# Two-block transformer on one core: the first two weight units in quarters, constants on a second queue, and no products over zero blocks of pooling and mask

### Which function is being tuned?

```python
def pool_layer(x, mem, ...):
    proj = rmsnorm(x, norm_mix) @ w_in                       # 1024 -> 1024
    u_pool, q_mem = proj[..., :768], proj[..., 768:]
    # group g of 4: trailing mean over (2, 4, 8, 16)[g] positions, minus u itself
    pooled = multiscale_pool(u_pool).reshape(b, s, 4, 192)
    grouped = jnp.einsum("bsgc,gcd->bsgd", pooled, w_group).reshape(b, s, 768) * scale
    mem_out = memory_attention(q_mem, *memory_kv(mem, mem_norm, w_mem_kv))
    x = x + jnp.concatenate([grouped, mem_out], axis=-1) @ w_out
    return x + swiglu(rmsnorm(x, norm_ffn), w_gu, w_down)

def stick_breaking_attention(q, k, v):                       # 12 heads of 64, blocks of 128 queries
    for i in range(s // 128):
        z = einsum("bhqd,bhkd->bhqk", qb, kb) * scale        # keys 0 .. end of the block
        mask = spos[None, :] < tpos[:, None]
        log_not = jnp.where(mask, log_sigmoid(-z), 0.0)
        later = lax.cumsum(log_not, axis=3, reverse=True) - log_not
        wts = jnp.where(mask, jnp.exp(log_sigmoid(z) + later), 0.0)
        outs.append(einsum("bhqk,bhkd->bhqd", wts, vb))
```

### What does the change do?

Loading: `ident` and the gamma rows are issued by ScalarE's queue and not by SyncE's. Splitting: unit 1 of `in` is split in four parts of 512 columns, as unit 0 was. TensorE: the pieces of units 0 and 1 are ordered hi by hi, lo by hi, hi by lo, with a wait of its own ahead of each input, where a piece waited for its lo part before its first product; the flips of the second half of x come after the fourth piece of unit 0 and not after the second. Filler: products of 512, 512 and 128 columns and later one of 512, where there were three and two of 512. Pooling: three products a channel group, of 128, 128 and 16 columns, where there were 256 and 128. Mask: the product that opens a bank covers the two diagonal blocks (256 columns in two pieces of 128) and no longer the middle block of zeros; the score product of keys 0 is done as two of 128 columns, where it was one of 256.

```diff
@@ -153,8 +153,8 @@
         sbE = over("sbE", 2 * 2 * 384)
         sbL = over("sbL", 2 * 2 * 384)
         sbW = over("sbW", 2 * 2 * 384)
-        sb_neg_r = place("sb_neg_r", 384, f32r, at=cur["at"])
-        cur["at"] += 384
+        sb_neg_r = place("sb_neg_r", 2 * P, f32r, at=cur["at"])
+        cur["at"] += 2 * P
         memPB = over("memPB", 4 * 512)
 
         cur["at"] = r1
@@ -233,7 +233,7 @@
             return t[:, (u % NRAW) * UNIT:(u % NRAW + 1) * UNIT]
 
         sb_tri, sb_ones = sbc[:, 0:P], sbc[:, P:2 * P]
-        sb_neg = sbc[:, 640:1024]
+        sb_neg = sbc[:, 512:1024].rearrange("p (z n) -> p z n", z=2)[:, :, P:2 * P]
 
 
         ssq, var, t1, t2 = tiny[:, 0:4], tiny[:, 4:6], tiny[:, 6:8], tiny[:, 208:210]
@@ -309,8 +309,6 @@
                              A["in"][0:P, :].rearrange("p (k n) -> p k n", k=2)[:, :, 512 * nb:512 * nb + 512])\
                     .then_inc(sem_, 16)
             x_half(0)
-            sp.dma_start(ident[:, :], A["ident"]).then_inc(s_cst, 16)
-            sp.dma_start(gamrow[0:NGROW, :], A["gamma_rows"]).then_inc(s_cst, 16)
             in_half(0, s_inl)
             in_half(1, s_raw[0])
 
@@ -398,6 +396,8 @@
         def _(act):
             A_ = nc.scalar.activation
             chain = [0]
+            act.dma_start(ident[:, :], A["ident"]).then_inc(s_cst, 16)
+            act.dma_start(gamrow[0:NGROW, :], A["gamma_rows"]).then_inc(s_cst, 16)
 
             def link(ins):
 
@@ -495,11 +495,13 @@
             k_x, k_m = SET["a_mix"], SET["mem"]
             to_a, to_m = [(GCOL["a_norm_mix"], a_hi)], [(GCOL["mem_norm"], m_hi)]
 
-            def part_hi(n):
-
-                if n % 2 == 0:
+            def part_hi(n, us=0):
+
+                if us:
+                    act.wait_ge(s_raw[1], 16)
+                elif n % 2 == 0:
                     act.wait_ge(*((s_raw[0], 16) if n else (s_inl, 16)))
-                v = slice(FIRST_PARTS[n], FIRST_PARTS[n] + 512)
+                v = slice(UNIT * us + FIRST_PARTS[n], UNIT * us + FIRST_PARTS[n] + 512)
                 A_(w_hi[:, v], raw[:, v], ACT.Copy).then_inc(s_hi if n == 3 else s_inh, 1)
             transposed_hi(k_x, to_a, (0,))
             part_hi(0)
@@ -507,7 +509,8 @@
             transposed_hi(k_x, to_a, (1,))
             part_hi(2)
             part_hi(3)
-            split_hi(U0["in"] + 1)
+            for n in range(4):
+                part_hi(n, 1)
             transposed_hi(k_x, to_a, (2, 3))
             split_hi(U0["in"] + 2)
             act.wait_ge(s_xl, 16)
@@ -642,7 +645,7 @@
             empty_group(G0["q"], both(qB, D, 0), "b_mix")
             act.preload_act_table_set("natural_log_exp_and_others")
             act.wait_ge(s_sbc, 16)
-            A_(sb_neg_r[:, :], sb_neg, ACT.Copy).then_inc(s_neg, 1)
+            A_(sb_neg_r[:, :].rearrange("p (z n) -> p z n", z=2), sb_neg, ACT.Copy).then_inc(s_neg, 1)
             q_copy(6, ch(qTB, 0, 2), 4, HD ** -0.5)
             act.wait_ge(s_mm, U0["q"] + 4)
             empty_group(G0["q"] + 1, both(qB, D, 512), "b_mix")
@@ -1000,10 +1003,10 @@
             k_x, k_m = SET["a_mix"], SET["mem"]
             to_a, to_m = [(GCOL["a_norm_mix"], a_hi, a_lo)], [(GCOL["mem_norm"], m_hi, m_lo)]
 
-            def part_lo(n):
-
-                dve.wait_ge(*((s_hi, 1) if n == 3 else (s_inh, n + 1)))
-                v = slice(FIRST_PARTS[n], FIRST_PARTS[n] + 512)
+            def part_lo(n, us=0):
+
+                dve.wait_ge(*((s_hi, us + 1) if n == 3 else (s_inh, 3 * us + n + 1)))
+                v = slice(UNIT * us + FIRST_PARTS[n], UNIT * us + FIRST_PARTS[n] + 512)
                 V.tensor_tensor(w_lo[:, v], raw[:, v], w_hi[:, v].bitcast(fp32), ALU.subtract)\
                     .then_inc(s_lo if n == 3 else s_ino, 1)
             transposed_lo(k_x, to_a, (0,))
@@ -1012,7 +1015,8 @@
             transposed_lo(k_x, to_a, (1,))
             part_lo(2)
             part_lo(3)
-            split_lo(U0["in"] + 1)
+            for n in range(4):
+                part_lo(n, 1)
             transposed_lo(k_x, to_a, (2, 3))
             split_lo(U0["in"] + 2)
             inverse_rms("a_mix").then_inc(s_rst, 1)
@@ -1585,17 +1589,17 @@
 
             MH, AH, HH = (m_hi, m_lo), (a_hi, a_lo), (h_hi, h_lo)
 
-            def warm_up(n):
-
-                for _k in range(n):
-                    MM(bank(7), pc[:, 0:P], pc[:, :], start=True, stop=True)
+            def warm_up(*cols):
+
+                for n in cols:
+                    MM(bank(7, 0, n), pc[:, 0:P], pc[:, 0:n], start=True, stop=True)
             pe.wait_ge(s_dve, 3)
-            warm_up(3)
+            warm_up(512, 512, 128)
             pe.wait_ge(s_cst, 32)
             nc.tensor.transpose(bank(0, 0, NGROW), gamrow[0:NGROW, :], ident[0:NGROW, 0:NGROW]).then_inc(s_gamT, 1)
             pe.wait_ge(s_xl, 16)
             flips(lambda T: tok(x_sb, D, T), (0, 1))
-            warm_up(2)
+            warm_up(512)
             pe.wait_ge(s_gam, 1)
 
             def mem_flip(r):
@@ -1608,20 +1612,32 @@
 
                 return mult_pieces(U0["in"] + j, [(2 * j + k, 2 * PAIR[G0["in"] + nb], 512, D * k + 512 * nb)], AH, 0, KC - 1,
                                    need=in_need)
-            for n in range(4):
-                pe.wait_ge(*((s_lo, 1) if n == 3 else (s_ino, n + 1)))
-                ins = in_piece(0, n // 2, n % 2)
-                if n == 3:
-                    ins.then_inc(s_mm, 1)
-                if n == 1:
-                    pe.wait_ge(s_x, 16)
-                    flips(lambda T: tok(x_sb, D, T), (2, 3))
-            pe.wait_ge(s_lo, 2)
-            in_piece(1, 0, 0)
-            in_piece(1, 0, 1)
-            in_piece(1, 1, 0)
+
+            def first_piece(us, n):
+
+                c, b = 2 * us + n % 2, 2 * PAIR[G0["in"] + n // 2]
+                cols = slice(FIRST_PARTS[n], FIRST_PARTS[n] + 512)
+                hi, lo = ring(w_hi, us)[:, cols], ring(w_lo, us)[:, cols]
+                pe.wait_ge(s_nhi, 4 * SET["a_mix"] + us + 1)
+                pe.wait_ge(*((s_hi, us + 1) if n == 3 else (s_inh, 3 * us + n + 1)))
+                for T in range(2):
+                    MM(bank(b + T), chT(a_hi, c, T), hi, start=c == 0, stop=False)
+                in_need(c)
+                for T in range(2):
+                    MM(bank(b + T), chT(a_lo, c, T), hi, start=False, stop=False)
+                pe.wait_ge(*((s_lo, us + 1) if n == 3 else (s_ino, 3 * us + n + 1)))
+                for T in range(2):
+                    ins = MM(bank(b + T), chT(a_hi, c, T), lo, start=False, stop=False)
+                return ins
+            for n in range(3):
+                first_piece(0, n)
+            first_piece(0, 3).then_inc(s_mm, 1)
+            pe.wait_ge(s_x, 16)
+            flips(lambda T: tok(x_sb, D, T), (2, 3))
+            for n in range(3):
+                first_piece(1, n)
             mem_flip(0)
-            in_piece(1, 1, 1).then_inc(s_mm, 1)
+            first_piece(1, 3).then_inc(s_mm, 1)
             pe.wait_ge(s_lo, 3)
             in_piece(2, 0, 0)
             in_piece(2, 0, 1)
@@ -1642,10 +1658,10 @@
             for r in range(4):
                 for c in (2 * r, 2 * r + 1):
                     o = S * (c % 2)
-                    for T in range(2):
+                    for n, (T, lo, hi) in enumerate(POOLED):
                         m0 = 1024 * T + S * (c // 2)
-                        ins = MM(ps[0:96, 4 + r, o + P * T:o + S], tok(projA, D, T)[:, 96 * c:96 * c + 96],
-                                 poolM[:, m0 + P * T:m0 + S], start=(T == 0), stop=(T == 1))
+                        ins = MM(ps[0:96, 4 + r, o + lo:o + hi], tok(projA, D, T)[:, 96 * c:96 * c + 96],
+                                 poolM[:, m0 + lo:m0 + hi], start=(n == 0), stop=(n == 2), skip_group_check=True)
                 ins.then_inc(s_pool, 1)
 
             def memory_piece(n):
@@ -1838,11 +1854,16 @@
                     pe.wait_ge(s_wt, p - 2)
                 banks = [SB_BANK[p % 3] + e for e in range(2)]
                 for e in range(2):
-                    MM(bank(banks[e], 0, 384), ident_r[:, :], sb_neg_r[:, :], start=True, stop=False,
+                    MM(bank(banks[e], 0, 512).rearrange("p (z n) -> p z n", z=2)[:, :, 0:P], ident_r[:, :],
+                       sb_neg_r[:, :].rearrange("p (z n) -> p z n", z=2), start=True, stop=False,
                        skip_group_check=True)
                 for e in range(2):
                     r = slice(64 * e, 64 * e + 64)
-                    MM(bank(banks[e], 0, 256), kTB[r, c:c + P], qTB[r, c:c + S], start=False, stop=False,
+                    MM(bank(banks[e], 0, P), kTB[r, c:c + P], qTB[r, c:c + P], start=False, stop=False,
+                       skip_group_check=True)
+                for e in range(2):
+                    r = slice(64 * e, 64 * e + 64)
+                    MM(bank(banks[e], P, S), kTB[r, c:c + P], qTB[r, c + P:c + S], start=False, stop=False,
                        skip_group_check=True)
```

(1 more changed line is left out.)

### What does the profiler show before the change?

One profiled execution on the slowest core, in us unless ns is written; L12 is line 12 of the kernel. 1 busy time (PEld: TensorE's weight loads), 2 busy tenths in 40 slices (PEclk: granted clock), 3 DMA queues, 4 the chain that ended last, 5 costly groups with the idle time before them and its releaser, 6 DMA issues.

```text
span 985.5 us, 12391 instructions
## 1 busy us (share of the span) xinstructions
PE 971.0 (99%) x4798; PEld 778.3 (79%) x4798; DVE 576.9 (59%) x851; ACT 495.0 (50%) x686; POOL 5.7 (1%) x13
## 2 busy tenths in 40 slices
PE   9999999999999999999999999999999999999996
PEld 6878888888888877788888878877677888888885
DVE  5653766555356455766556438588764675546434
ACT  6654644434345664644444337557665454445332
POOL 0000000000000000000000001000000000000000
PEclk9999999999999999999999999999999999999998
DMA  9614555455445311555545548532323555445551
GB/s 348 221 62 172 190 192 192 170 194 191 173 173 209 144 70 44 207 177 177 204 173 198 207 161 327 198 130 88 127 87 128 171 201 184 170 172 194 205 177 43
DMA packets 25924, 168.76 MB, mean 171 GB/s; under 512 B 2792, under 2 KB 3798, under 8 KB 6679
## 3 DMA queue, kind: packets, MB, share of 16 engines
q1 hardware_dynamic: 24647, 163.57, 46.5%
q0 software_dynamic: 1232, 4.57, 1.2%
HBM read 167.05 MB, written 1.08 MB: 171 GB/s over the span
## 4 chain that ended last, share of the span: by engine, by line
PE 96%; DVE 2%; ACT 1%; DMA 0%; issue 0%; ACTq 0%; DVEq 0%
PE ps L1459 81%; PE ps L1575 1%; PE ps L2122 1%; PE ps L1792 1%; PE ps L2133 1%; PE ps L2152 1%; PE ps L2234 1%; PE ps L1857 1%; PE ps L1684 1%; PE ps L1675 1%; PE ps L1535 1%; PE ps L1591 1%; PE ps L1647 1%; PE ps L1945 1%; DMA raw<-in_b_gu 0%; DVE w_both L885 0%
## 5 line engine op out<-in xcount | busy, mean ns | idle before, releaser
L885 DVE TENSOR_TENSOR w_both<-raw,w_both 128x2048 fp32r<-128x2048 f32 x150 | 342.1, 2286 | 201.9 <-ACT w_both L413 201.9
L1459 PE MATMUL ps<-w_both,a_hi 128*128 128x512 f32 (+1 forms) x1536 | 414.5, 392 | 0.9 <-DVE w_both L1007 0.4
L413 ACT ACTIVATE w_both<-raw 128x2048 fp32r<-128x2048 f32 x150 | 286.4, 1916 | 182.6 <-DMA raw<-in_down 43.6
L1459 PEld LDWEIGHTS ps<-w_both,a_hi 128*128 128x128 f32 x1536 | 281.2, 188 | 61.3 <-issue 7.0
L1459 PE MATMUL ps<-w_both,a_lo 128*128 128x512 f32 (+1 forms) x768 | 235.2, 387 | 0.0
L1459 PEld LDWEIGHTS ps<-w_both,a_lo 128*128 128x128 f32 x768 | 143.6, 188 | 30.2
L1459 PE MATMUL ps<-w_both,h_hi 128*128 128x512 f32 x576 | 158.4, 396 | 0.0
L1459 PEld LDWEIGHTS ps<-w_both,h_hi 128*128 128x128 f32 x576 | 107.5, 188 | 25.6
L1459 PE MATMUL ps<-w_both,h_lo 128*128 128x512 f32 x288 | 90.4, 395 | 0.0
L1459 PE MATMUL ps<-w_both,m_hi 128*128 128x512 f32 x256 | 72.5, 405 | 1.9 <-DVE w_both L885 1.9
L588 ACT ACTIVATE mlp_a<-ps,tiny 128x256 f32<-128x256 f32 x44 | 18.5, 471 | 99.0 <-PE ps L1459 99.0
(11 more groups left out here) (243 smaller groups left out, 686.8 us busy)
## 6 DMA issues: line engine op xcount, KB each, us to landing
raw<-in_a_gu SPq DMA_DIRECT2D x22, 1024.0 KB, 4.8
raw<-in_b_gu SPq DMA_DIRECT2D x22, 1024.0 KB, 4.8
raw<-in_up SPq DMA_DIRECT2D x16, 1024.0 KB, 4.8
raw<-in_down SPq DMA_DIRECT2D x16, 1024.0 KB, 4.8
raw<-in_a_down SPq DMA_DIRECT2D x11, 1024.0 KB, 4.8
raw<-in_b_down SPq DMA_DIRECT2D x11, 1024.0 KB, 4.8
raw<-in_front SPq DMA_DIRECT2D x8, 1024.0 KB, 4.9
raw<-in_gates SPq DMA_DIRECT2D x8, 1024.0 KB, 4.8
```

What stands on the lines that cost most here:

```text
L413: A_(ring(w_hi, us)[:, 0:n], ring(raw, us)[:, 0:n], ACT.Copy).then_inc(s_hi, 1)
L885: V.tensor_tensor(ring(w_lo, us)[:, 0:n], ring(raw, us)[:, 0:n], ring(w_hi, us)[:, 0:n].bitcast(fp32), ALU.subtract).then_inc(s_lo, 1)
L1459: ins = MM(ps[:, b + T, 0:wd], chT(parts[ap_], c, T), wp[wp_][:, off:off + wd], start=(c == first and pn == 0), stop=(c == last and pn == 2))
```

### How long did it take before?

| | before |
|---|---|
| median of 3 runs | 986.06 us (985.57 to 986.33) |
| the profiled execution | 987.31 us |
| its span | 985.5 us |
| TensorE products (PE) busy | 971.0 us, 99% of the span, 4798 products |
| VectorE (DVE) busy | 576.9 us, 59% |
| ScalarE (ACT) busy | 495.0 us, 50% |
| share of PE in the chain that ended last | 96% |
| PE's waits between 0 and 400 us | 1.6 us for the zeroed tile `pc`, 0.5 us for `sbL`, 0.4 us for `w_both` |
| PE busy, 0 to 10.3 us | 8.29 us |
| PE busy, 10.3 to 40 us | 29.69 us of 29.70 |

### Faster or slower?

New time over old: 0.9961, so close to no change.

| | before | after |
|---|---|---|
| median of 6 runs each, same chip | 985.95 us (985.57 to 986.33) | 981.86 us (981.65 to 984.02) |
| ratio of the times | | 0.9961, 95% interval 0.9951 to 0.9971 |
| profiled execution, its span | 987.31 us, 985.5 us | 984.02 us, 982.2 us |
| PE busy, products | 971.0 us, 4798 | 968.5 us, 4836 |

The change makes the kernel 4.1 us (0.4%) faster by the medians; the interval of the ratio is 2.9 to 4.8 us.

The account below looks back on a forecast made before the run. The prediction took TensorE to bound the kernel almost everywhere. From 986.06 us it took 1.6 us for the start and 0.7 us for pooling, with nothing for mask and scores, giving 983.8 us, range 982.1 to 985.3.

Parts of the forecast that it names:

- That TensorE bounds the kernel and what comes off it reaches the end: Whole kernel: TensorE is busy 99% of the span, so time taken off it should reach the end nearly whole.
- The start, put at 1.6 us: First unit's loading and pieces: hi products no longer held by the rest, less filler, constants off the first queue; 1.6 us gained.
- up to 1.2 us: Start: less filler and constants off the first queue move the flips of x forward some tenths more, at most 1.2 us.
- Pooling, put at 0.7 us: Pooling: 112 of each 384 columns go, 1.56 us; eight 16-column products with weight loads leave about half, 0.7 us gained.
- Mask and scores, put at nothing: Attention scores: shorter mask saves about 0.1 us a head pair, the split score products cost about 0.1; six pairs, nothing.
- The rival, a lower clock in the first unit: First unit: less filler leaves TensorE at its lower clock, four pieces' 5.5 us double, about 989 us; chance of slower 0.04.

### Why was the prediction right in direction and 1.9 us short?

The forecast was 983.8 us, 982.1 to 985.3, with faster as the likeliest; the kernel took 981.86 us where it took 985.95 before. The median is 0.24 us under the range. As a ratio the result is 0.9961 (0.9951 to 0.9971), and the lower end of the range is 982.1 / 986.06 = 0.9960, so it is at the edge. The gain was forecast at 2.3 us and measured at 4.1 us. The main cause of the gain is the start: with the new start alone the kernel took 983.43 us beside 987.08 us on the same chip, and with the shorter products alone 986.20 us. The times of each of these kernels are in two groups, which go with the clock behind an idle stretch of TensorE at 752 us; compared within the lower group the start gains 2.8 us, the shorter products 1.4 us and the whole change 4.2 us.

- **That TensorE bounds the kernel and what comes off it reaches the end: right.** The lead that the two profiles show at 49 us (2.08 us) is still there at 340 us (2.1 us), and the one at 371 us (2.68 us) is 2.9 us at the last products. One reading of the forecast was not so: it had no wait of TensorE but at the start, and among the score products both kernels wait 0.55 us for VectorE's `sbL`. What was saved ahead of that wait was kept all the same, since the wait came 2.3 us sooner too (347.91 against 350.20 us).
- **The start, put at 1.6 us: right in kind, mis-sized, 2.8 us by the times.** In three pairs of profiles it was worth 2.0, 2.1 and 3.5 us at the first flips of `memx`. The forecast took the start of the first piece, held by the rest of its quarter, as what set the pace. That held: the first product came at 8.42 us and not 10.31, and the first piece was over at 9.89 us, where the forecast had 10.6. It left out a later wait: before, TensorE had to flip the second half of x after the second of unit 0's four pieces, and two executions with that start show it waiting 0.81 and 0.98 us for those data. The row of the profile before had hidden it, with only 0.26 us of weight load waiting for them. Moving the flips behind the fourth piece fills that time with products; with the flips alone put back, the start became 0.97 us longer. With each piece waiting for its lo part again it became 0.93 us longer, and with the old filler 0.8 to 1.1 us, inside the "up to 1.2 us" that the forecast allowed for it and the queue together, and of which its 1.6 us held some 0.5. These three don't add up to the whole.
- **Pooling, put at 0.7 us: mis-sized, 0.32 us.** The forecast priced a column at 1.74 ns from the length of the group's record (5.36 us), which overlaps the next; from start to start it is 5.12 us for 3072 columns, 1.667 ns. The 112 columns of each 384 went, but the forecast kept half of their 1.56 us as the price of eight short products, by judgement alone. Pooling took 4.80 us after. Its 256 remaining wide columns per group cost 8 x 256 x 1.667 ns = 3.41 us at that rate, which leaves 1.39 us, 0.17 us for each product of 16 columns, where its columns would take 0.027 us. Such a product shows as two records with a weight load each, 0.087 us a record, and the loads around the short records start 0.083 to 0.085 us apart (44.579, 44.662, 44.747 us), so the loads set the pace there. The Trainium skill, "TensorE: Matmul & The Clock Gate", section "LDWEIGHTS (loading the stationary operand)", states that a load takes its columns divided by 1.2 in ns; for the 96 columns here that is an estimate of 80 ns, near the 83 to 87 ns of this trace.
- **Mask and scores, put at nothing: wrong, 0.6 us.** The step that failed is the claim that each round of score products has some 0.1 us that doesn't shrink, so that splitting one in two costs 0.1 us a pair. The rounds took 0.86 us a pair in two and 0.87 us in three. Of the three, the middle one took 0.22 us and the first and last 0.33 and 0.32 us: the extra 0.1 us stands where products on all 128 rows and products on 64 rows follow each other, and not at every round. That the change of rows is the reason is a reading of these rows, and no run tested it. So the mask's saving of 0.1 us a pair stayed, six times.
- **The rival, a lower clock in the first unit: did not come true.** The first products of 512 columns ran at their full pace (the six of the second piece from 9.89 to 11.25 us, 0.23 us each). The work ahead of them ran slower for a while: the records of equal filler products start 0.86 us apart before the flips of x (4.34 and 5.20 us, before the change) and 0.43 us apart after them (8.46 and 8.89 us), twice as fast. The flips of x took 1.90 us in the profile of the changed kernel and 1.04 us in that of the changed kernel with the stretch at 752 us filled, whose start is the same. The profile's column of the granted clock has 1.00 in all of this, so that it was the clock is inferred from these durations. The Trainium skill, "TensorE: Matmul & The Clock Gate", section "What's actually happening", states that the number of products at the low clock differs between executions of one kernel; these two executions of the same start agree.
- **What the forecast did not have: the clock at 755 us.** TensorE idles 1.9 us at 752 us, and in some executions the granted clock then goes to 0.50 (1.2 GHz) for a while, which costs 1.6 us. With that stretch filled by products the clock stayed at 1.00 and the changed kernel's times were 981.73 to 982.44 us, without the 984.0 us that two of its six executions had. The same filler took the kernel before from two groups (985.4 to 986.5 and 987.1 to 988.1 us) to one, 985.8 to 986.8 us. It is no part of the gain, since the six times of before compared here were all of the lower group.

Open are the worth of the second queue by itself (with the constants back on the first queue the kernel took 983.91 us, its upper times equal to the changed kernel's and its lower ones 1 us above), and 0.35 us of the profiles' lead that appears only in the last additions to x, where the products' records show none. It comes with the new start: against before, the profile of the new start alone has it and that of the shorter products alone doesn't.

### What carries over to other kernels?

Ahead of a first stretch in which loads set the pace, look for each place where the bound engine needs late data and put ready work before it; one profile of such a place isn't enough, since its wait for x was 0 to 1 us from execution to execution. Look whether small constants slow the queue that brings the first large tiles, and whether anything waits for those: here the rate behind the constants was 124 to 283 GB/s with them on that queue and 299 to 409 without, and with the flips already moved no wait of TensorE came from it in the profiles. When the times of a kernel fall into groups, compare group with group: the medians made the start four fifths of the gain, the groups two thirds. When zero columns are cut from a product, price what remains by its weight loads too: a product of 16 columns cost 0.17 us, as much as 104 columns of a wide one.

### What did the runs show of the hardware that was not expected?

- An identity of 64 KB and 39 KB of gamma rows, in rows of 512 bytes, queued between two large loads, went with a DMA rate of 124 and 125 GB/s over 1.6 us in two executions and of 270 and 283 GB/s in two others; with them on another queue it was 383 to 409 GB/s in five executions and 299 in one.
- One idle stretch of 1.9 us in a kernel that is busy 99% of the time was followed by the lower clock in five of eight profiled executions and not in three, and the times fell into two groups, about 1.4 us apart before the change and 2.2 us after it. Filled with products, the upper group was gone (10 of 10 times, where 11 of 21 had been in it).
- In the kernel before, records of equal filler products of TensorE started 0.86 us apart up to 5.2 us and 0.43 us apart from 8 us on, while the profile's column of the granted clock had 1.00 throughout.
- Two score products on different halves of the rows ran as a pair: 0.22 us for a round of two with 128 columns each, the pace that one alone would have (0.21 us for 128 columns by the pooling rate of 1.667 ns).
